# One program for attention and experts: all K/Q/V first, attention in units of 32 tokens, the later units among the first 70 gathers

**Trace summary.** The page is one execution under the profiler, slowest core; times in us unless marked ns, Lnnn a source line. Parts: engine busy times, 40 slices in busy tenths (PEclk is TensorE's granted clock), DMA queues, the critical chain, the costliest instruction groups (busy, mean ns, idle before and its releaser), DMA issues.

```text
span 1138.9 us, 10721 instructions; the slowest of 8 cores (1104.4 to 1138.9 us)
## 1 busy us (share of the span) xinstructions
PE 756.1 (66%) x3542; PEld 323.0 (28%) x3542; DVE 657.6 (58%) x1493; ACT 426.4 (37%) x1137; POOL 351.1 (31%) x287
## 2 busy tenths in 40 slices
PE   3697999886788456565665666687678765643332
PEld 2576888453233011111111111122223222310000
DVE  3877765315685167338436734775565686578334
ACT  3233433421434133323432442353344545355222
POOL 2633410001233143333333333333323323234340
PEclk9898888777898799999999989899989976655555
DMA  8481300088999999999999999999998999799994
GB/s 225 134 267 56 93 1 2 0 259 314 322 332 315 340 333 329 331 331 330 324 333 333 326 323 341 344 330 340 340 314 285 333 307 322 274 315 337 335 341 159
DMA packets 44744, 312.31 MB, mean 274 GB/s; under 512 B 5384, under 2 KB 6152, under 8 KB 11280
## 3 DMA queue, kind: packets, MB, share of 16 engines
q0 software_dynamic: 36864, 268.45, 70.1%
q1 hardware_dynamic: 7824, 43.17, 12.2%
HBM read 311.34 MB, written 0.26 MB: 274 GB/s over the span
## 4 chain that ended last, share of the span: by engine, by line
DMA 37%; DVE 16%; PE 16%; ACT 7%; issue 3%; POOL 0%; POOLq 0%; DVEq 0%; ACTq 0%
DMA wo<-in_pk_uv,ew_eidx 25%; DMA vecs<-in_pk_uv,ew_eidx 12%; DVE wo L1322 5%; PE accA L913 4%; PE ew_accB L913 3%; DVE vecs L1322 2%; ACT ew_diag L1140 2%; PE ew_cb L866 2%; ACT ew_hw L1135 2%; PE accA L908 1%; ACT ew_hg L1133 1%; PE ew_cb L1033 1%; ACT oT L1167 1%; DVE ew_stats L1365 1%; PE ew_accB L848 1%
## 5 line engine op out<-in xcount | busy, mean ns | idle before, releaser
L837 POOL DMA_INDIRECT wo<-in_pk_uv,ew_eidx x205 | 236.7, 1154 | 555.3 <-PE accA L913 224.9
L1322 DVE SCALAR_TENSOR_TENSOR wo<-wo,ew_xrep 128x1024 f32<-128x1024 f32 x205 | 250.0, 1223 | 229.5 <-DMA wo<-in_pk_uv,ew_eidx 227.9
L913 PE MATMUL accA<-wo,ew_diag 128*32 128x512 f32 x412 | 207.4, 631 | 126.9 <-ACT ew_diag L1140 126.4
L1133 ACT ACTIVATE ew_hg<-ew_h 128x1 f32<-128x1 f32 x256 | 51.7, 202 | 442.8 <-DVE wo L1322 356.0
L913 PE MATMUL ew_accB<-wo,ew_diag 128*32 128x512 f32 x204 | 103.9, 638 | 43.9 <-ACT ew_diag L1140 43.8
L913 PEld LDWEIGHTS accA<-wo,ew_diag 128*32 128x32 f32 x412 | 38.9, 113 | 285.8 <-ACT ew_diag L1140 211.4
L908 PE MATMUL accA<-wo,ew_diag 128*32 128x256 f32 x408 | 52.3, 592 | 90.2 <-ACT ew_diag L1140 90.1
L1322 DVE SCALAR_TENSOR_TENSOR vecs<-vecs,ew_xrep 128x1024 f32<-128x1024 f32 x51 | 62.4, 1224 | 65.6 <-DMA vecs<-in_pk_uv,ew_eidx 65.3
L219 POOL TENSOR_TENSOR da_wl<-da_w,da_wh 128x1024 fp32r<-128x1024 f32 x24 | 60.4, 2533 | 98.3 <-ACT da_wh L357 98.3
L837 POOL DMA_INDIRECT vecs<-in_pk_uv,ew_eidx x51 | 53.2, 1042 | 109.7 <-PE accA L913 55.0
L1140 ACT ACTIVATE ew_diag<-sel,ew_hw 128x32 f32<-128x32 f32 x256 | 82.2, 321 | 8.5
(11 more groups left out here) (226 smaller groups left out, 1142.3 us busy)
## 6 DMA issues: line engine op xcount, KB each, us to landing
da_w<-in_da_w SPq DMA_DIRECT2D x24, 512.0 KB, 4.4
ew_wq<-in_pk_wq SPq DMA_DIRECT2D x2, 4096.0 KB, 18.7
ew_sw_w<-in_sw_w SPq DMA_DIRECT2D x1, 5120.0 KB
wo<-in_da_w_o SPq DMA_DIRECT2D x1, 4096.0 KB, 19.2
ew_wo<-in_sw_w_o SPq DMA_DIRECT2D x1, 4096.0 KB
wo<-in_pk_uv,ew_eidx POOLq DMA_INDIRECT x205, 11.0
wo<-in_x_t SPq DMA_DIRECT2D x4, 512.0 KB, 8.5
vecs<-in_ln SPq DMA_DIRECT2D x2, 512.0 KB, 23.4
```

What stands on the lines that cost most here:

```text
L837: pool.indirect_dma_start(out=ring[s % RING][:], out_offset=None, in_=a[f"pk_uv{int(m >= BLOCKS0)}"], in_offset=bass.IndirectOffsetOnAxis( ...
L913: last = pe.matmul(acc[part, half], diag[:, s % 4], ring[s % RING][:, D + half * 512:D + (half + 1) * 512], start=(k == 0), stop=(k == STE ...
L1133: act.activation(hg[:, m % 2, at], h[:, m % 2, at], ACT.Gelu).then_inc(gelu_done, 1)
L1322: dve.scalar_tensor_tensor(out=u, in0=u, scalar=1.0, in1=xrep[:, b], op0=ALU.mult, op1=ALU.mult, accum_out=h[:, b, k:k + 1]).then_inc(dot_ ...
```

**Old kernel.**

- time, median of 3 runs: 1139.47 us (1132.83 to 1141.14)
- the profiled execution, span of its slowest core (core 1): 1138.9 us
- spans of its other cores: 1104.4 to 1133.4 us
- busy: PE, DVE, ACT, POOL: 756.1, 657.6, 426.4, 351.1 us
- DMA, whole span: 312.31 MB, mean 274 GB/s
- software queue (the gathers): 268.45 MB, 70.1% of 16 engines' span
- L1322, VectorE's product of one gather: 1.22 us, 205 + 51 times
- L913, TensorE's sum of one gather (blocks 0 to 5): 1.92 us by the chain of waits

**Computes.**

```python
def reference(x, ...):
    for i in range(2):
        if i == 0: mix = diff_attention(x, ...)   # 8 heads, 2 softmaxes each, causal over 512 tokens
        else:      mix = swa_attention(x, ...)    # window of 128
        x = layer_norm(ALPHA * x + mix, ln1_g[i], ln1_b[i])
        x = layer_norm(ALPHA * x + peer(x, ...), ln2_g[i], ln2_b[i])

def diff_attention(x, w_qkv, ...):
    q, k, v = split(x @ w_qkv, 3)                 # rope on q and k
    a = softmax(q1 @ k1.T * scale) - lam * softmax(q2 @ k2.T * scale)
    return (rms_norm(a @ v, g) * (1 - lambda_init)) @ w_o

def peer(x, w_query, sub_keys, u_emb, v_emb):     # per token: 8 heads x 16 experts
    q = x @ w_query
    s1, i1 = top_k(q[..., 0] @ keys[0].T, 16); s2, i2 = top_k(q[..., 1] @ keys[1].T, 16)
    top_s, eidx = top_k(s1[:, None] + s2[None], 16)
    w = softmax(top_s) * gelu(u_emb[eidx] @ x)
    return sum(w * v_emb[eidx])
```

**Modification.** The two parts become one program, with tiles of the first part overlaid by those of the second in named regions. K and Q of all 8 heads are projected first (16 tiles), then V (8 tiles); the subtraction that makes the low part moves from GpSimd to VectorE, and the halves of the rotation are swapped by ScalarE copies. The attention is done in 12 units of 32 tokens x 4 heads (scores of 4 heads side by side on the partitions, keys cut to 384 or 512), two units for each block of 32 tokens. Units 0 and 1 and the norm, queries and routing of block 0 stand before the gathers; units 2 and 3 are begun there. The rest, with the norm and queries of blocks 1 to 5, is placed among the first 70 steps. The weights `sw_w` and `wo1` of the second layer are loaded when the attention's tiles are free, which is among the gathers. Routing queries of the first layer are made per block, 4 x 256 columns wide, instead of for all 192 tokens at once.

```diff
-        @block.gpsimd
-        def _(pool):
-            for g in range(TURNS * CHUNKS):
...
-                pool.tensor_tensor(wl[:, :, cols], w[:, g % W_RING], wh[:, :, cols].bitcast(F32), ALU.subtract
-                                   ).then_inc(wl_ready, 1)
...
+            for g in range(3, TILES):
+                load(g)
...
+            sp.wait_ge(av0_done, UNITS * BLOCKS0)
+            sp.dma_start(sw_w[:], a["sw_w"]).then_inc(sw_w_loaded, 16)
+            sp.wait_ge(x0_ready, BLOCKS0)
...
+            sp.dma_start(wo1[:], a["sw_w_o"]).then_inc(wo1_loaded, 16)
+            sp.wait_ge(rq0_tok_done, QUARTERS * BLOCKS0)
+            sp.dma_start(wq[:], a["pk_wq"][1]).then_inc(wq1_loaded, 16)
...
+        def unit_plan(engine, s, k):
+
+            return {"pe": {k: [("scores", s)], k + 4: [("turn_exps0", s)], k + 6: [("values", s)],
+                           k + 10: [("turn_out", s)], **({k + 12: [("mix", s // UNITS)]} if s % UNITS else {})},
+                    "act": {k + 2: [("exps", s)], k + 5: [("copy_exps0", s)], k + 7: [("take", s)],
+                            k + 8: [("head_root", s)], k + 11: [("copy_out", s)]},
+                    "dve": {k + 1: [("maxima", s)], k + 3: [("combine", s)], k + 8: [("head_moment", s)],
+                            k + 9: [("head_norm", s)]}}[engine]
+
+        def first_norm_plan(engine, b, k):
+
+            return {"pe": {k + 3: [("turn_first", b)], k + 5: [("first_queries", b, 0)],
+                           k + 6: [("first_queries", b, 1)], k + 8: [("turn_first_queries", b)]},
+                    "act": {k: [("join_mix", b)], k + 1: [("root_first", b)], k + 4: [("copy_first", b)],
+                            k + 7: [("join_first_queries", b)], k + 9: [("copy_first_queries", b)]},
+                    "dve": {k + 1: [("moments_first", b)], k + 2: [("norm_first", b)]}}[engine]
+
+        UNITS_AT = {2: 2, 3: 12, 4: 22, 5: 42}
...
+                for g in range(UNITS):
+                    parts.append(unit_plan(engine, UNITS * b + g, UNITS_AT[b] + 5 * g))
+                parts.append(first_norm_plan(engine, b, UNITS_AT[b] + 18))
...
-                        pool.wait_ge(mix0_done, 4)
-                    if s == 4:
-
-                        pool.wait_ge(x0_ready, 2)
+                        pool.wait_ge(tile_done, TILES)
...
+            def project(g):
...
+                for c in range(C):
...
+                    pe.matmul(part, whl[:, slot, 0, cols], xh[:, c, toks], start=(c == 0), stop=False)
+                    pe.matmul(part, whl[:, slot, 0, cols], xl[:, c, toks], start=False, stop=False)
+                    last = pe.matmul(part, whl[:, slot, 1, cols], xh[:, c, toks], start=False, stop=(c == C - 1))
...
+            for g in range(V0):
+                project(g)
+                if g == 11:
+                    scores(0)
+            turn_exps0(0)
+            project_values(V0)
+            scores(1)
+            project_values(V0 + 1)
+            project_values(V0 + 2)
+            turn_exps0(1)
+            project_values(V0 + 3)
+            project_values(V0 + 4)
+            values(0)
+            project_values(V0 + 5)
+            turn_out(0)
+            project_values(V0 + 6)
+            project_values(V0 + 7)
+            values(1)
+            scores(2)
+            turn_out(1)
+            mix(0)
+            turn_first(0)
+            turn_exps0(2)
+            first_queries(0, 0)
+            first_queries(0, 1)
+            turn_first_queries(0)
+            values(2)
+            route(0)
+            scores(3)
             for m in range(BLOCKS):
                 between = plan("pe", m)
...
-            moments_first(0)
-            norm_first(0)
+            for g in range(V0):
+                rope(g)
+                split_low(g + 4)
...
+                if g == 12:
+                    maxima(0)
+                if g == 14:
+                    combine(0)
...
```

More of the change, by code:

```diff
@@ L52 @@
 RING = 5
+NT = T // P
+HEADS = 8
+FOUR = 4
+UNITS = HEADS // FOUR
+TILES = 3 * HEADS
+V0 = 2 * HEADS
+SLOTS = 7
+W_RING = 2
 LN2_0, LN1_1, LN2_1, SW_BO = 0, 2, 4, 6
@@ L555, in experts_and_window, with overlay @@
-def experts_and_window(nc, a, ident, iota_rank, sel, oT0, wo0, xA, xB, vecs, accA, out):
+def overlay(nc, ctx, name, *groups):
+    found, most = {}, 0
+    for group in groups:
+        size = 0
+        with ExitStack() as inner:
+            for tensor, shape, dt in group:
+                found[tensor] = inner.enter_context(nc.sbuf_tensor(tensor, shape, dt))
+                size += -(-4 * math.prod(shape[1:]) // 32) * 32
+        most = max(most, size)
+    ctx.enter_context(nc.sbuf_tensor(name, [P, most // 4], F32))
+    return found
@@ L563, in experts_and_window, with trunk @@
+def trunk(nc, a, out):
     CHUNKS = 10
     GROUPS = 4
-    FOURS = 4
     with ExitStack() as ctx:
+        ident, iota_rank, sel = constants(nc, ctx)
         def sb(name, shape, dt=F32):
@@ new lines, in trunk @@
+        E0, ET0, o0, sq, oT0, pad, after, g_row = (region["da_" + n] for n in (
+            "E", "ET", "o", "sq", "oT", "pad", "after", "g_row"))
+        crossed = ET0[:].rearrange("p n a b -> p n (a b)")
+        lam_row, lam_prod, lam_sum, lam_exp, neg_lam = (region["da_lam_" + n] if n != "neg" else region["da_neg_lam"]
+                                                        for n in ("row", "prod", "sum", "exp", "neg"))
+        nmax0, rsum0, rinv0, ratio0, ss, rms, rstd0 = (region["da_" + n] for n in (
+            "nmax", "rsum", "rinv", "ratio", "ss", "rms", "rstd"))
@@ new lines, in trunk @@
+        cos, sin, bias, bv, sinks, masks, et_a, et_b, kT, v1 = (region["ew_" + n] for n in (
+            "cos", "sin", "bias", "bv", "sinks", "masks", "et_a", "et_b", "kT", "v1"))
+        q_raw, q_cross, q_rot, k_raw, k_cross, o, oT = (region["ew_" + n] for n in (
+            "q_raw", "q_cross", "q_rot", "k_raw", "k_cross", "o", "oT"))
+        mx, mh, nmax, sarg, sexp, rsum, den, rinv = (region["ew_w_" + n] for n in (
+            "mx", "mh", "nmax", "sarg", "sexp", "rsum", "den", "rinv"))
@@ L707, in vectors, with load @@
                                  ).then_inc(vecs_loaded[part.start // TB], 16)
-            sp.dma_start(wq0, a["pk_wq0"]).then_inc(wq0_loaded, 16)
+            def load(g):
+                if g >= W_RING:
+                    sp.wait_ge(wl_ready, g - W_RING + 1)
+                sp.dma_start(w[:, g % W_RING], a["da_w"][g]).then_inc(w_loaded[g % W_RING], 16)
+            load(0)
+            for n in range(4):
+                sp.dma_start(x_stage[:, 2 * n:2 * n + 2], a["x_t"][:, 2 * n:2 * n + 2]).then_inc(xt_loaded[n], 16)
@@ new lines, in _ @@
+            for g in range(3, TILES):
+                load(g)
+                if g == 10:
+                    sp.wait_ge(xl_ready, C)
+                    sp.dma_start(wo[:], a["da_w_o"]).then_inc(wo0_loaded, 16)
+                    sp.dma_start(xA[:], a["x_a"]).then_inc(x_loaded, 16)
+                    sp.dma_start(xB[:], a["x_b"]).then_inc(x_loaded, 16)
+            sp.wait_ge(rot_ready, V0)
+            for r, dst in enumerate((gain, shift)):
+                sp.dma_start(dst[:], a["ln1_0"][r].partition_broadcast(P)).then_inc(rows0_loaded, 16)
@@ new lines, in trunk, with late_units @@
+        UNITS_AT = {2: 2, 3: 12, 4: 22, 5: 42}
+        def late_units(engine):
+            parts = [{"pe": {1: [("turn_exps0", 3)], 3: [("values", 3)], 4: [("turn_out", 2)],
+                             7: [("turn_out", 3)], 9: [("mix", 1)]},
+                      "act": {0: [("head_root", 2)], 2: [("copy_exps0", 3)], 4: [("take", 3)],
+                              5: [("head_root", 3), ("copy_out", 2)], 8: [("copy_out", 3)]},
+                      "dve": {0: [("head_moment", 2), ("combine", 3)], 1: [("head_norm", 2)], 5: [("head_moment", 3)],
+                              6: [("head_norm", 3)]}}[engine],
+                     first_norm_plan(engine, 1, 10)]
+            for b in range(2, BLOCKS0):
+                for g in range(UNITS):
+                    parts.append(unit_plan(engine, UNITS * b + g, UNITS_AT[b] + 5 * g))
+                parts.append(first_norm_plan(engine, b, UNITS_AT[b] + 18))
+            return parts
@@ L871, in queries_own, with out_bank_read @@
-            def queries_own(head):
-                pe.wait_ge(xt0_out, 2)
-                for c in range(C):
-                    last = pe.matmul(cb[:, 3, head * OWN:(head + 1) * OWN], wq0[:, head, c], xT0[:, c, WINDOW:],
-                                     start=(c == 0), stop=(c == C - 1))
-                if head == PH - 1:
-                    last.then_inc(rq0_done, 1)
+            count = {"units": 0, "routes": 0, "values": 0, "turned": 0, "mixed": 0}
+            def out_bank_read():
+                for ready, n in ((o0_out, count["values"]), (ot0_out, count["turned"]), (op0_out, count["mixed"])):
+                    if n:
+                        pe.wait_ge(ready, n)
@@ new lines, in project_values @@
```

(222 more changed lines are left out.)

812 lines of the change are left out of this document (253 added, 559 removed).

**Effect.** New time over old: 1.0344, so slower.

The changed kernel takes 1174.85 us (median of 4 runs, 1169.43 to 1178.58) against 1136.72 us for the kernel before in the same comparison. The ratio is 1.0344, with a 95% interval of 1.0278 to 1.0409: it is slower by 3.4%. The profiled execution has a span of 1173.7 us on its slowest core, core 1 again.

The account below looks back on a forecast made before the run. From the first gather on, the transfers were taken to bound the kernel. 1139 us, minus 66 for the earlier first gather, plus 28 for moved loads and 14 for the dense stretch, gave 1115 us, between 1088 and 1146.

Parts of the forecast that it names:

- the 14 us forecast as lost: First 70 gathers: expert sums and attention sharing TensorE and VectorE in order would cost 14 us.
- a stretch before (757 to 920 us): Equally dense stretch of the kernel before, used as price: 49 gathers in 163 us with the DMA at 0.95.
- The work itself: First 70 gathers, some 225 us: about 134 us expert sums and 80 us attention on TensorE, about 210 us on VectorE.
- The prediction's own way to the other side: First 70 gathers: both engines' in-order queues fall behind, 4.2 us a gather not 3.3, costing 65 us; 1166 us; slower: 0.17.
- The first gather: Start of the gathers: first one issued at about 211 us instead of 276.8, 66 us won.
- The chain behind the projections: Before the first gather: values, head norm, output projection, layer norm, queries and routing, summed to about 44 us.
- the length of the projections: K/Q/V products on TensorE: about 125 us, with some 15 us for attention of block 0 and stalls.
- their start: K/Q/V products on TensorE: started at about 27 us and kept fed, through at about 167 us.
- The loads: 5,120 and 4,096 KB weight loads moved among the gathers: 9.4 MB at 331 GB/s cost 28 us.
- The sum with the measured terms: Whole kernel: the forecast's sum was 1139 - 66 + 28 + 14 = 1115 us.

**Why the prediction was wrong.**

1115 us were forecast with a range to 1146, and 1174.85 us were measured: the kernel became slower where a gain was forecast.

- **The main cause.** The attention placed among the first 70 gathers slowed them. Gathers 1 to 56 took 260.8 us instead of 184.7, with the DMA engines 0.65 busy instead of 0.98 and no engine full. The cause shown, for 41 of the 91 us named below, is the distance between the stages of a unit: VectorE asked for the scores one step after TensorE was to make them, and for other answers one or two steps after. In that stretch it spent 79 us waiting for the other engines, 36.6 of them for scores. With the same work spread over 21 steps instead of 12, those 79 us fell to 31, the stretch to 218.6 us, and the kernel took 1133.65 us, as fast as before the change (ratio 0.9993, 0.9962 to 1.0025). That edit moves the later norms and one routing with the units; with the scores alone made two steps earlier, and nothing else moved, the stretch still fell by 23 us, to 237.8, and the time to 1154.5 us (ratio 1.0211, 1.0088 to 1.0334, against 1.0344 for the changed kernel).
- **The step that failed** is the 14 us forecast as lost where the attention stands among the gathers. By the same count it is 91 us: 119.4 us lost between gathers 1 and 76, less 28 for the loads. It was priced by busy times and by a stretch before (757 to 920 us) that looked as dense. The work itself was counted rightly on VectorE: about 210 us forecast over the first 70 gathers, 206 us measured between gathers 1 and 76. What was put at nothing was the waiting of one list for another, 79 us of it on VectorE before gather 56, and it depends on how far apart the stages are placed. The prediction's own way to the other side, lists that fall behind, 4.2 us a gather over 70 gathers and 1166 us, is what happened: 4.74 us a gather over the first 55. It held a slower kernel to have a chance of 0.17.
- **The first gather** was forecast at 211 us, 66 us earlier; it came at 193.4, 83.4 us earlier. The chain behind the projections was right: 44 us forecast, 43.0 from the end of the last V product at 150.4 us to the gather. So was the length of the projections, 140 us forecast and 138.6 measured. What was off is their start, taken for 27 us: TensorE's first product starts at 11.8 us, and so the projections ended 17 us sooner than the 167 us taken for them.
- **The loads** were forecast at 28 us for 9.4 MB and this held: issued twice, they cost 24 us more by the medians, 32 by the ratios.
- **The sum with the measured terms**: 1139 - 83 + 28 + 91 = 1175 us. The 91 us are what the 28 us of loads leave of the measured loss, so this sum shows where the time is and tests nothing.
- **What the 91 us are made of.** Spreading the stages gives back 41 us of gathers 1 to 97. Leaving the attention of the eight late units out altogether gives back 66 us, with 1111.7 us as the time. So about 25 us more go to the units' work and the waits that are left. The last 24 or so stay with no late unit there. By subtraction they belong to the output projection, norms and routing queries of blocks 1 to 5, where VectorE waits 16 us for ScalarE's copies of projected rows.
- **What it was not.** With a copy for the root in eight head norms, and so 15 or 16 fewer table loads of 1.28 us, the changed kernel took 1169.5 us (ratio 1.0383, against 1.0344) and the one with spread stages 1133.0 us (0.9974, against 0.9993): no difference in either.
- **What stays open.** The granted clock was 0.80 in the slow stretch, 0.85 with the stages spread and 0.89 before (each on the slowest core of its run), and the mean of an expert-sum matmul record there went from 745 to 685 ns with the spread stages. Over gathers 1 to 97 the same 1,637 matmul records of TensorE took 288.8 us in the changed kernel and 269.3 with the stages spread, so a part of the 41 us can be the clock. Whether the clock fell because TensorE stood idle, and what of the loss it made, no run separates. The 35 table loads that remained in gathers 1 to 56 with the root left out, those for the exponentials among them, were not tested either. Nor was it tried whether the norms, with their own stages spread, would give back the 16 us.

**What to carry to other kernels.**

When work of several engines is placed in in-order lists between the steps of a pipeline, check the distance of every hop, above all from a late engine of the step back to an early one: the answer must be there when the early engine's list comes to it. Here three steps from scores to maxima were enough and one was not (36.6 us of waits against 4.3); two was not tried for all units. Compare each stretch between the same iterations before and after; here a DMA share that fell from 0.98 to 0.65 while no engine was full was the sign of lists that wait for each other. And a start moved forward is worth only what the pipeline keeps: weight loads that used to run before the first gather cost their bytes once they stand among the gathers.

**What the runs showed of the hardware.**

- TensorE's clock moved between its two levels within a few microseconds of this stretch. From 196 to 204 us TensorE was idle and the granted clock 0.50 (1.2 GHz). From 206 to 210 us it was 0.80 on average, and from 222 to 227 us 0.50 again, right after a wait of 4.75 us for ScalarE. The four records of one expert sum take 1.90 us where the granted clock is 1.00 (210 to 214 us) and 3.62 us where it is 0.50 (306 to 310 us), as these two of the chain of waits of the changed kernel show:

```profile
212.41 1.90 PE accA L706 x4
...
306.17 3.62 PE accA L706 x4
```

- The rest of the gathers kept its pace in every variant: gathers 76 to 256 took 588.27 us before and 588.24 after, and gathers 97 to 256 took 516 to 522 us on the slowest core of all eight kernels.
